# First block's attention: head pairs interleaved with the query projection and the output projection, a ring of score banks, rotary embedding by a lane shuffle

## The chip, the cores and the metric

The kernel runs on one core of a Trainium2 chip. The metric is device microseconds from start to end of one execution. Five engines work beside each other, each with an instruction stream of its own: PE (matrix products), DVE (vector work), ACT (scalar functions, one function table at a time), POOL and SP, which here issues nearly all DMAs. They meet through semaphores: an instruction waits until a counter has reached a number. TensorE's clock is granted by the chip at one of two levels, 1.2 or 2.4 GHz; a profile writes the granted clock as a share, 0.50 or 1.00.

## The reference

Two transformer blocks on 256 tokens of 1024 features, then a third of another kind and a last norm. The change touches the attention of the first block alone:

```
def rmsnorm(x, gain):  y = x * rsqrt(mean(x*x) + EPS);  return y * gain
def partial_rope(x, positions):          # on 16 of the 64 features of a head, half = 8
    rot = concat([x1*cos - x2*sin, x2*cos + x1*sin]);  return concat([rot, x[16:]])
def sliding_window_sink_attention(h, positions, w_qkv, q_gain, k_gain, sinks, w_o):
    q, k, v = split(h @ w_qkv)           # 16 query heads, 2 key/value heads, 64 features each
    q = partial_rope(rmsnorm(q, q_gain)); k = partial_rope(rmsnorm(k, k_gain))
    # each query sees the keys of the last 128 positions, and one sink logit per head
    p = softmax(concat([mask(q @ k.T * scale), sink]))[..., :-1]
    return (p @ v) @ w_o
...
mod = cond @ ada_w[i] + ada_b[i]         # sh1, sc1, g1, sh2, sc2, g2 of each layer
x = x + g1 * sliding_window_sink_attention(rmsnorm(x, norm1_g) * (1 + sc1) + sh1, ...)
x = x + g2 * swiglu(rmsnorm(x, norm2_g) * (1 + sc2) + sh2, w_gate, w_up, w_down)
```

## The kernel before

Activations lie transposed: 128 features on the partitions, 256 tokens along the row, eight such tiles for 1024 features. All weights come as *units* of 1 MB, each by two DMAs of 512 KB into one of four RAW buffers. ACT copies a unit to its high part (`high`, L668), DVE takes the rest (`low`, L1067), and PE multiplies three products for each piece of 128 by 128 weights: high by high, low by high, high by low (`three`, L1727 to L1729). A unit has 16 pieces, 48 matmuls. A buffer is loaded again when ACT and DVE have read it.

The modulation weights (`ada_w`) come as blocks of two 1 MB halves into ADA buffers. Blocks 0 to 10 are multiplied on PE (`ada_block`, 16 matmuls of a block at L1853); SP issues a half of a later block when PE has done with the buffer (L483). DVE turns the result (`ada_turn`, L1104 and L1106), PE adds up (`fold_reduce`) and DVE adds the bias (`fold_bias`). From block 11 on DVE sums the weights itself.

There is no scheduler: each engine's program is written out by hand, and the order in which a line stands is the order in which its engine comes to it. In the part in question:

- The query, key and value projections run first. For each of nine tiles ACT squares it and scales it by the gain (`qa_take`), PE sums the squares (L1886), and the rotary embedding is: DVE times cosine (L1389), PE multiplies by a rotation matrix (L2014), DVE times sine (L1393), DVE adds (L1397).
- Then a loop over eight pairs of heads. For pair b+2 PE computes scores (`sa_scores`, L2067 to L2071) into two PSUM banks of M; DVE takes row maxima (L1432 and the small L1446, L1448, L1451); ACT the exponentials (L858, four pieces) and that of the sink (L863); DVE divides (L1457 to L1463); PE turns the probabilities (L2081), both heads one after the other, each into a bank of its own; ACT copies the turned ones (L877); PE multiplies by the values (`sa_rows`, L2091 to L2095); ACT and DVE split the result into high and low (L868, L1470). Scores go by two sets of two banks, so scores b wait for the whole exponential b-2.
- Blocks 5, 6 and 7 stand between the query projection and the loop, blocks 8, 9 and 10 in it behind pairs 1, 3 and 5.
- The output projection (`group(U0["wo_a"], ...)`) follows the loop: four units. ACT's and DVE's split of units 1 to 3 stands behind the loop too.
- Then the feed-forward part. Its norm runs beside `first_group` (L1794 on), which multiplies the not yet normed X. ACT's order there is: per tile UH and the square (L688, L689), `high(base, 2)` for the third unit of the gate and up weights (L668), then the root (L693). DVE takes the reciprocal (L1173), PE spreads it (L1894), and what follows needs the spread.

Of the kernel before, what the change touches and what calls it, by code (L numbers as in the profile page):

```python
# [30 lines left out]
P = 128  # L31
# [63 lines left out]


# [34 lines left out]
KEPT = [("ident", P), ("cols", 8), ("sel", 32), ("ones", P), ("rot", P), ("blk", P), ("tneg", P), ("oneg", P)]  # L131
# [9 lines left out]
def constants():  # L141
# [6 lines left out]
    rot = np.zeros((P, P), np.float32)  # L148
    for base in (0, HD):
        for d in range(half):  # L150
            rot[base + d + half, base + d] = -1.0
            rot[base + d, base + d + half] = 1.0
    k[:, K0["rot"]:K0["rot"] + P] = rot
# [34 lines left out]
ROUND = 1.5 * 2.0 ** 23  # L188


def build(nc, a, out):
    ctx = ExitStack()
    with ctx:
# [37 lines left out]
        with s1:  # L231
# [15 lines left out]
            QSQ = sb("QSQ", [P, 2, T], F32, s1)  # L247
            QSTD = sb("QSTD", [P, 3, 16], F32, s1)
            QRS = sb("QRS", [P, 3, 16], F32, s1)
            QN = sb("QN", [P, 4, T], F32, s1)  # L250
# [61 lines left out]

        ON_SUMS = [AUX[:, 5, 32:34], AUX[:, 1, 0:2]]
# [37 lines left out]
        def mod(layer, chunk, i, n=1):  # L351
# [3 lines left out]
        IDENT, ROTM, BLK, ONES, TNEG, ONEG = (kc(n) for n in ("ident", "rot", "blk", "ones", "tneg", "oneg"))  # L355
# [29 lines left out]
        qa_sq, qa_gain, qa_ssq, qa_std, qa_rs, qa_spread, qa_n, qa_rot, qa_c, qa_t2, qa_q, ks_t, ks_ready, v_turn, v_turned, va_ready = (  # L385
            sem(n) for n in ("qa_sq", "qa_gain", "qa_ssq", "qa_std", "qa_rs", "qa_spread", "qa_n", "qa_rot", "qa_c", "qa_t2", "qa_q", "ks_t", "ks_ready", "v_turn", "v_turned", "va_ready"))
# [82 lines left out]
        def _(sp):  # L469
# [146 lines left out]
        def _(pool):  # L616
# [17 lines left out]

            for n in range(1, 5):
                square_sum(n)
# [19 lines left out]
        def _(act):  # L656
# [152 lines left out]
            def qa_take(i):  # L809
# [4 lines left out]
                if i >= 2:  # L814
                    act.wait_ge(qa_ssq, i - 1)
                act.activation(QSQ[:, i % 2, :], M[:, QA_PRODUCT[i], :], ACT.Square).then_inc(qa_sq, 1)
                if i >= 4:
                    act.wait_ge(qa_rot, i - 3)
                    act.wait_ge(qa_c, i - 3)
                rows = QA[:, 8, :] if i == 0 else QN[:, i % 4, :]  # L820
# [3 lines left out]
            def qa_roots(g):  # L824

                n = len(QA_GROUPS[g])
                act.wait_ge(qa_ssq, QA_GROUPS[g][-1] + 1)
                act.activation(QSTD[:, g, 0:4 * n], AUX[:, 2 * (g % 2), 0:4 * n], ACT.Sqrt, bias=cc(C_EPS)).then_inc(qa_std, 1)
# [14 lines left out]
            qa_roots(1)  # L843
            high(U0["wo_a"], 0)
            for i in range(5, 9):
                qa_take(i)
            qa_roots(2)
            act.preload_act_table(ACT.Exp)

            def sa_exp(b):  # L850
# [4 lines left out]
                for e in range(2):  # L855
                    for blk, lo, hi in ((0, 0, P), (1, P, 3 * P)):
                        root = 4 * (b % 4) + 2 * blk + e
                        act.activation(PR[:, b % 2, e, lo:hi], MB[:, 2 - 2 * (b % 2) + e, lo:hi], ACT.Exp,  # L858
# [10 lines left out]

            sa_exp(0)  # L870
            sa_exp(1)
            for b in range(8):
                for e in range(2):
                    act.wait_ge(sa_tr, 2 * b + e + 1)
                    if b >= 2:
                        act.wait_ge(sa_o, b - 1)
                    act.activation(PT[:, b % 2, e, :], AB4[:, e, 0:384], ACT.Copy).then_inc(sa_ptc, 1)  # L877
                if b > 0:
                    attn_high(b - 1)
                if b + 2 < 8:  # L880
                    sa_exp(b + 2)
            attn_high(7)
            for k in range(1, 4):
                high(U0["wo_a"], k)
# [174 lines left out]
        def _(dve):  # L1059
# [323 lines left out]
            def qa_rope(i):  # L1383
# [9 lines left out]
                dve.tensor_tensor(QT2[:, i % 2, :], AUX[:, 4, :], SIN[:, :], ALU.mult).then_inc(qa_t2, 1)  # L1393
# [19 lines left out]
            low(base, 4)  # L1413
            ada_turn(4)
            qa_group(1)
            ada_turn(5)
            low(U0["wo_a"], 0)
# [8 lines left out]
            def sa_max(b):  # L1426
# [4 lines left out]
                for blk, lo, hi in ((0, 0, P), (1, P, 3 * P)):  # L1431
                    dve.reduce_max(SM[:, p, 0, blk:4:2], MB[:, 2 - 2 * p:4 - 2 * p, lo:hi], AX_X).then_inc(sa_m, 1)  # L1432
                dve.wait_ge(sa_m, 2 * b + 2)
# [40 lines left out]
            qa_group(2)  # L1474
            ada_turn(6)
            sa_divide(0)
            sa_max(1)
            ada_turn(7)
            for b in range(8):
                if b + 1 < 8:  # L1480
                    sa_divide(b + 1)
                if b == 1:
                    qa_recip(2)
# [4 lines left out]
                if b in (0, 4):  # L1488
                    fold_bias(1 + b // 4)
                elif b in (1, 3, 5):  # L1490
                    ada_turn(8 + b // 2)
            attn_low(1, 7)
            for k in range(1, 4):
                low(U0["wo_a"], k)
            add_out("wo_a", 0, 0)

            def before_ffn_a():
                coefficients(1)
                add_out("wo_a", 0, 1)
            feed_forward(0, before_ffn_a)  # L1500
# [223 lines left out]
        def _(pe):  # L1724
# [263 lines left out]
            def qa_mean(i):  # L1988
# [3 lines left out]
                if i == first and g == 1:  # L1992
                    pe.wait_ge(vc_ready, ROW_TILES)
                if i == first and g == 2:
                    pe.wait_ge(qa_std, 1)
# [419 lines left out]
```

## Time and profile before

| | |
|---|---|
| three runs | 975.68, 979.61, 980.55 us, median 979.61 |
| profiled execution, first to last instruction | 976.8 us (the page gives no time around it) |
| PE busy | 937.0 us, 96% |
| DVE, ACT, POOL busy | 756.9, 484.8, 39.4 us |
| query projection, second unit's half, to the loop | 57.6 to 96 us of the span |
| loop over the head pairs | 96 to 131.5 us |
| output projection | 131.5 to about 156.3 us |
| `first_group` | from 156.30 us |

The rows further down are of this one execution. A timeline row gives the start, the busy time, engine, line, operation, out and in, and the number of instructions joined in it; a bracket tells how long the engine had been idle and what ended that. A window row gives each engine's busy time in a stretch, then the granted clock (PEclk) and the DMA's share and rate.

### The profile page before, as it was taken

Reading aid. Unit: us, or ns where it says so; the run is one execution under the profiler, and the core shown is the slowest. Engines: PE = TensorE matmul, PEld = TensorE weight load, DVE = VectorE, ACT = ScalarE, POOL = GpSimd, SP = SyncE. Lnnn points to the kernel's source line nnn. Section 1 sums busy time; section 2 is a strip of 40 time slices with the busy share of each in tenths; the row PEclk is TensorE's granted clock in tenths of the full one; section 3 lists DMA queues with packets and bytes.
Section 4 is the critical chain, followed back from the end, with each engine's and each line's share of the span. In section 5 each row is a group of like instructions: output and inputs, shape, how many; then the busy total and the mean of one; then the engine's idle time right before and its main releaser. Section 6 shows DMA issues by size and latency. Waiting matters only on the chain.

```text
span 976.8 us, 19474 instructions
## 1 busy us (share of the span) xinstructions
PE 937.0 (96%) x7691; PEld 878.8 (90%) x7691; DVE 756.9 (77%) x1118; ACT 484.8 (50%) x722; POOL 39.4 (4%) x58
## 2 busy tenths in 40 slices
PE   4798789999999999999999999999999999999997
PEld 1685479999999999988999999999988999999997
DVE  2637656998779989687699975999995699985832
ACT  3633656554423366654755443336665565443432
POOL 0400001000000010000100000003000100000001
PEclk9897989999999999999999999999999999999999
DMA  9967735799839978574159992997785259992911
GB/s 332 376 229 271 259 132 171 232 291 334 306 123 369 372 256 293 182 250 139 54 171 336 303 331 72 384 363 256 262 215 160 101 172 322 323 310 78 366 64 65
DMA packets 147474, 235.01 MB, mean 241 GB/s; under 512 B 6746, under 2 KB 78082, under 8 KB 147410
## 3 DMA queue, kind: packets, MB, share of 16 engines
q1 hardware_dynamic: 145296, 230.87, 68.8%
q0 software_dynamic: 1408, 2.62, 0.9%
q8 instruction: 43, 0.70, 0.3%
q10 hardware_dynamic: 706, 0.64, 0.3%
q14 instruction: 21, 0.17, 0.1%
HBM read 230.79 MB, written 1.05 MB: 237 GB/s over the span
## 4 chain that ended last, share of the span: by engine, by line
PE 83%; DVE 8%; ACT 3%; DMA 2%; issue 2%; POOL 1%; SPq 0%; DVEq 0%; ACTq 0%; POOLq 0%
PE M L1727 21%; PE M L1728 20%; PE M L1729 20%; DVE WL L1067 2%; DMA TMP<-in_x 2%; PE AUX L1886 2%; PE AUX L1853 1%; PE M L1745 1%; PE M L1747 1%; PE M L1751 1%; PE AUX L2314 1%; ACT PR L858 1%; POOL SQS L633 1%; PE AUX L1794 1%; PE AUX L1799 1%
## 5 line engine op out<-in xcount | busy, mean ns | idle before, releaser
L668 ACT ACTIVATE WH<-RAW 128x2048 fp32r<-128x2048 f32 x135 | 257.3, 1913 | 223.5 <-DMA RAW<-in_w_down 69.7
L1727 PE MATMUL M<-XH,WH 128*128 128x256 f32 x1264 | 361.9, 286 | 3.8 <-DVE XL L1353 2.8
L1728 PE MATMUL M<-XL,WH 128*128 128x256 f32 x1264 | 358.3, 283 | 0.0
L1729 PE MATMUL M<-XH,WL 128*128 128x256 f32 x1264 | 358.2, 283 | 0.0
L1067 DVE TENSOR_TENSOR WL<-RAW,WH 128x2048 fp32r<-128x2048 f32 x135 | 308.4, 2293 | 40.7 <-ACT WH L668 40.3
L1727 PEld LDWEIGHTS M<-XH,WH 128*128 128x128 f32 x1264 | 242.9, 192 | 6.7 <-issue 6.3
L1728 PEld LDWEIGHTS M<-XL,WH 128*128 128x128 f32 x1264 | 243.1, 192 | 0.3
L1729 PEld LDWEIGHTS M<-XH,WL 128*128 128x128 f32 x1264 | 243.0, 192 | 0.0
L1084 DVE SCALAR_TENSOR_TENSOR ACC<-ADA,COND,ACC 128x512 f32<-128x512 f32 x203 | 152.5, 751 | 7.0 <-DMA ADA<-in_ada_f_w 0.3
L1727 PE MATMUL M<-MH,WH 128*128 (+1 forms) x528 | 150.6, 285 | 1.2 <-DVE WL L1067 0.4
L1728 PE MATMUL M<-ML,WH 128*128 (+1 forms) x528 | 149.4, 283 | 0.0
L1729 PE MATMUL M<-MH,WL 128*128 (+1 forms) x528 | 149.3, 283 | 0.0
L1727 PEld LDWEIGHTS M<-MH,WH 128*128 128x128 f32 x528 | 101.2, 192 | 3.1 <-issue 3.0
L1728 PEld LDWEIGHTS M<-ML,WH 128*128 128x128 f32 x528 | 101.3, 192 | 0.0
L1729 PEld LDWEIGHTS M<-MH,WL 128*128 128x128 f32 x528 | 101.3, 192 | 0.0
L717 ACT ACTIVATE MH<-TMP 128x256 f32 (+1 forms) x66 | 24.8, 416 | 49.0 <-DVE TMP L1202 41.9
L1127 DVE SCALAR_TENSOR_TENSOR X<-M,MOD,X 128x256 f32<-128x256 f32 x48 | 20.5, 477 | 17.9 <-PE M L1729 17.9
L629 POOL TENSOR_TENSOR SQS<-TMP 128x256 f32<-128x256 f32 x6 | 4.7, 779 | 710.0 <-ACT TMP L689 707.8
L1115 DVE TENSOR_TENSOR MOD<-AUX,VC 128x16 f32<-128x16 f32 (+1 forms) x11 | 1.9, 172 | 35.0 <-PE AUX L1837 35.0
L711 ACT ACTIVATE TMP<-M 128x256 f32<-128x256 f32 x60 | 19.3, 373 | 19.2 <-PE M L1729 19.2
L1745 PE MATMUL M<-XH,WH 128*128 128x256 f32 x96 | 25.3, 294 | 0.0
L1211 DVE TENSOR_TENSOR ML<-TMP,MH 128x256 f32 (+1 forms) x66 | 24.8, 418 | 0.5 <-ACT MH L717 0.5
(316 smaller groups left out, 1254.5 us busy)
## 6 DMA issues: line engine op xcount, KB each, us to landing
ADA<-in_ada_w SPq DMA_DIRECT2D x68, 1024.0 KB, 6.0
RAW<-in_w_gate SPq DMA_DIRECT2D x44, 512.0 KB, 6.5
RAW<-in_w_up SPq DMA_DIRECT2D x44, 512.0 KB, 8.0
RAW<-in_w_down SPq DMA_DIRECT2D x44, 512.0 KB, 7.8
RAW<-in_w_ffn_in SPq DMA_DIRECT2D x44, 512.0 KB, 6.8
RAW<-in_wqkv_b SPq DMA_DIRECT2D x24, 512.0 KB, 5.1
RAW<-in_w_ffn_out SPq DMA_DIRECT2D x22, 512.0 KB, 7.2
RAW<-in_w_in SPq DMA_DIRECT2D x16, 512.0 KB, 6.9
```

The costliest lines, as they stand in the source:

```text
L668: act.activation(WH[:, s, :], RAW[:, s, :], ACT.Copy).then_inc(h_ready, 1)
L711: act.activation(TMP[:, 2 * g + n, :], M[:, 4 * g + n, :], ACT.Silu).then_inc(silu_ready, 1)
L717: act.activation(MHF[:, bass.ds((i * 4 + 2 * g + n) * T, T)], TMP[:, 4 + 2 * g + n, :], ACT.Copy).then_inc(midh_ready, 1)
L1067: dve.tensor_tensor(WL[:, s, :], RAW[:, s, :], WH[:, s, :], ALU.subtract).then_inc(l_ready, 1)
L1084: dve.scalar_tensor_tensor(out=acc, in0=w, scalar=scale, in1=acc, op0=ALU.mult, op1=ALU.add).then_inc(a_chain, 1)
L1127: dve.scalar_tensor_tensor(out=X[:, j, :], in0=M[:, j, :], scalar=mod(layer, chunk, j), in1=X[:, j, :], op0=ALU.mult, op1=ALU.add).then_in ...
L1211: dve.tensor_tensor(MLF[:, at], TMP[:, 4 + 2 * g + n, :], MHF[:, at], ALU.subtract).then_inc(mid_ready, 1)
L1727: pe.matmul(out_ap, wh, xh, start=start, stop=False, skip_group_check=True)
L1728: pe.matmul(out_ap, wh, xl, start=False, stop=False, skip_group_check=True)
L1729: return pe.matmul(out_ap, wl, xh, start=False, stop=stop, skip_group_check=True)
L1745: pe.matmul(M[:, tau, :], WH[:, s, cols], xh, start=first and q == 0 and tau % 2 == 0, stop=False, skip_group_check=True)
L1886: mm = pe.matmul(sums[:, n * m:n * m + n], squares[:, m * P:(m + 1) * P], columns, start=first and m == 0, stop=last, skip_group_check=True)
```

## The change

The two halves of the work around the loop move into it.

- Query projection: the pieces of its last two units are ordered by output tile. Scores 0 stand behind tile 2 (the third tile of query unit 3), scores 1 behind tile 4, and tiles 6 and 7 stand inside pair 0.
- Output projection, first half of the output features: `out_row(kt)` multiplies head pair kt by its 12 matmuls, five of them between the two turns of pairs 3 to 7, three behind the loop. The second half stays behind the loop as two units.
- Score banks: a ring of three single banks instead of two sets of two; scores b wait for the first half of the exponential b-1. Of turned probabilities there is one bank, so the second turn of a pair waits for ACT's copy of the first. In ACT's order a copy, `attn_high` of the pair before, a copy and then the exponential follow each other. The row maxima are four instructions instead of two.
- Rotary embedding: the rotation matmul goes, and with it a 64 KB constant; DVE shuffles lanes within groups of 32 (L1408 of the changed kernel) and the sign is put into the sine's table. That of tiles 5 to 8 moves into DVE's loop, ahead of the maxima of pairs 2 and 3.
- The second group's root: ACT adds EPS and POOL raises to the power -0.5, instead of root and reciprocal. The function table of the exponential is loaded once before the loop.
- Modulation: block 5 stands behind pair 0, 6 behind 2, 7 behind 3, 8 behind 5, block 9 behind `out_row(6)`, block 10 behind the last unit of the output projection. Loads on SP follow.
- ACT and DVE split units 0 and 1 of the output projection ahead of the loop or at its start, 2 and 3 at pairs 6 and 7.

PE's program at one head pair of the kernel before, in the loop's middle (KS, QA: keys and queries; PR, PT: probabilities, turned; ADA: modulation weights):

```order
L2067 MATMUL M<-KS,QA 128x128
L2067 MATMUL M<-QA 128x128
L2069 MATMUL M<-KS,QA 128x256
L2069 MATMUL M<-QA 128x256
L2071 MATMUL M<-MASKA,IDB 128x384 x2
L2081 MATMUL AUX<-CONST,PR 128x128 x6
L2091 MATMUL AUX<-PT,VA 64x128 x2
L2093 MATMUL AUX<-PT,VA 64x128 x2
L2095 MATMUL AUX<-PT,VA 64x128 x2
```

The same place on PE in the changed kernel, a pair with `out_row` (XH, XL: attention's result in two parts; WH, WL: the weights' parts):

```order
L2105 MATMUL M<-MASKA,IDB 128x384 x2
L2117 MATMUL AUX<-CONST,PR 128x128 x3
L1748 MATMUL M<-XH,WH 128x256
L1749 MATMUL M<-XL,WH 128x256
L1750 MATMUL M<-XH,WL 128x256
...
L2117 MATMUL AUX<-CONST,PR 128x128 x3
L2129 MATMUL AUX<-PT,VA 64x128 x2
L2131 MATMUL AUX<-PT,VA 64x128 x2
L2133 MATMUL AUX<-PT,VA 64x128 x2
L1874 MATMUL AUX<-ADA,COND 32x512 x8
```

Between the two turns there are now twelve matmuls of the output projection (four times the three shown), and in this pair the modulation block 7 follows.

DVE's program around a division in the kernel before, second and third pair:

```order
L1457 TENSOR_TENSOR SM<-RS_SUM,SM 128x4
L1459 RECIPROCAL SM<-SM 128x4
L1463 TENSOR_SCALAR PR<-PR,SM 128x128
L1463 TENSOR_SCALAR PR<-PR,SM 128x256
...
L1432 TENSOR_REDUCE SM<-M 128x2 x2
L1446 TENSOR_TENSOR SM<-SM,QRS 128x4
L1448 SCALAR_TENSOR_TENSOR SM<-SM,NSINK 128x4
```

DVE's program at the same place of the changed kernel, behind the division of pair 1 (QN: a tile of queries, QT: what is to be added to it):

```order
L1480 TENSOR_SCALAR PR<-PR,SM 128x256
L1405 TENSOR_TENSOR QA<-QN,COS 128x256
L1408 STREAM_SHUFFLE QT<-QN 128x256
L1410 TENSOR_TENSOR QT<-QT,SIN 128x256
L1414 TENSOR_TENSOR QA<-QA,QT 128x256
...
L1449 TENSOR_REDUCE SM<-M 128x1 x4
L1463 TENSOR_TENSOR SM<-SM,QRS 128x4
L1465 SCALAR_TENSOR_TENSOR SM<-SM,NSINK 128x4
```

Two embeddings now stand between the division and the maxima of pair 2, and two more in the next round.

SP's program in the kernel before, from the last units of the output projection to the first of the feed-forward part:

```order
L483 DMA ADA<-in_ada_w 128x4x512 x2
L499 DMA RAW<-in_wo_a 128x2x512 x2
L483 DMA ADA<-in_ada_w 128x4x512 x6
L507 DMA RAW<-in_w_gate 128x4x256
L508 DMA RAW<-in_w_up 128x4x256
L507 DMA RAW<-in_w_gate 128x4x256
L508 DMA RAW<-in_w_up 128x4x256
L483 DMA ADA<-in_ada_w 128x4x512
```

SP's program in the changed kernel, the same stretch:

```order
L485 DMA ADA<-in_ada_w 128x4x512 x2
L501 DMA RAW<-in_wo_a 128x2x512 x2
L485 DMA ADA<-in_ada_w 128x4x512 x8
L509 DMA RAW<-in_w_gate 128x4x256
L510 DMA RAW<-in_w_up 128x4x256
L509 DMA RAW<-in_w_gate 128x4x256
L510 DMA RAW<-in_w_up 128x4x256
L485 DMA ADA<-in_ada_w 128x4x512
```

The order is nearly the same; what a half waits for is not: the x8 are blocks 7 to 10, whose buffers PE now frees at pair 2 and later, up to the end of the attention, and the single half at the end waits for block 10, which now stands right before `first_group`.

The diff, cut to what the parts above speak of:

```
-KEPT = [("ident", P), ("cols", 8), ("sel", 32), ("ones", P), ("rot", P), ("blk", P), ...]
+KEPT = [("ident", P), ("cols", 8), ("sel", 32), ("ones", P), ("blk", P), ...]
+ADA_TURNS = {0: 5, 2: 6, 3: 7, 5: 8}
-        c[base:base + half, C_INVF] = inv
+        c[base:base + half, C_INVF] = -inv
+        SCORES = [AB4[:, 0, :], MB[:, 2, :], MB[:, 3, :]]
+        TURNED_P = AB4[:, 1, 0:3 * P]
...   SP
-            for k in range(4):
+            load_square(U0["wo_a"], 0, wo_a_src, 0)
+            for k in range(1, 4):
                 load_square(U0["wo_a"], k, wo_a_src, 512 * (k // 2))
-                ada_block(5 + k)
-            for b in range(9, 11):
+                ada_block(4 + k)
+            for b in range(8, 11):
                 ada_block(b)
...   POOL
+            pool.wait_ge(half_in, 1)
+            pool.wait_ge(qa_std, 3)
+            pool.tensor_tensor(QRS[:, 2, :], QSTD[:, 2, :], HALF_ROOT[:, :], ALU.pow).then_inc(qa_rs, 1)
...   ACT
             for b in range(8):
-                for e in range(2):
-                    ... copy of the turned probabilities (b, e)
+                turned_copy(b, 0)
                 if b > 0:
                     attn_high(b - 1)
+                else:
+                    qa_take(5)
+                    qa_take(6)
+                turned_copy(b, 1)
                 if b + 2 < 8:
                     sa_exp(b + 2)
+                else:
+                    high(U0["wo_a"], b - 4)
...   DVE
-                dve.wait_ge(qa_rot, i + 1)
-                dve.tensor_tensor(QT2[:, i % 2, :], AUX[:, 4, :], SIN[:, :], ALU.mult)
+                dve.stream_shuffle(QT2[:, i % 2, :], QN[:, i % 4, :], HALVES_SWAPPED)
+                dve.wait_ge(qa_sh, i + 1)
+                dve.tensor_tensor(QT2[:, i % 2, :], QT2[:, i % 2, :], SIN[:, :], ALU.mult)
...
+                if b < 2:
+                    for i in range(5 + 2 * b, 7 + 2 * b):
+                        qa_rope(i)
+                        qa_add(i)
                 if b + 2 < 8:
                     sa_max(b + 2)
                 if b > 0:
                     attn_low(1, b - 1)
...   PE
-                if b >= 2:
-                    pe.wait_ge(sa_p, 4 * b - 4)
+                if b >= 1:
+                    pe.wait_ge(sa_p, 4 * b - 2)
...
+            def out_row(kt):
+                k, q = kt // 4, kt % 4
+                for n in range(4):
+                    mm = three(M[:, n, :], WH[:, s, cols], WL[:, s, cols], *operand(kt), ...)
...
             for b in range(8):
                 if b + 2 < 8:
                     sa_scores(b + 2)
-                sa_turn(b)
+                sa_turn(b, 0)
+                if b == 0:
+                    query_tile(6)
+                    query_tile(7)
+                elif b >= 3:
+                    out_row(b - 3)
+                sa_turn(b, 1)
                 if b > 0:
                     sa_rows(b - 1)
+                if b in ADA_TURNS:
+                    ada_block(ADA_TURNS[b])
...
+            out_row(5)
             sa_rows(7)
-            group(U0["wo_a"], 0, 0, 0, 1)
-            group(U0["wo_a"], 1, 1)
+            out_row(6)
+            ada_block(9)
+            out_row(7)
+            unit(U0["wo_a"], 2, 0, last_tiles, range(0, 4), operand, True, False)
+            fold_reduce(2)
+            unit(U0["wo_a"], 3, 0, last_tiles, range(4, 8), operand, False, True)
+            ada_block(10)
             feed_forward(0)
```

## Rows read from the trace of the kernel before

**Rows 1.** The page's head.

```profile
span 976.8 us, 19474 instructions
```

**Rows 2.** Chain of waits in the loop: start, length (us), engine, tile and line.

```profile
113.63 0.22 ACT PR L858
...
115.90 0.17 DVE SM L1457
...
117.32 0.94 DVE SM L1432 x2
...
118.68 0.22 ACT PR L858
```

**Rows 3.** Windows: busy us (instructions) by engine, clock, DMA share, GB/s.

```profile
85.00:90.00 5.00, 4.02 (x16) 2.78 (x16) 3.27 (x9) 3.31 (x9) 0.00 (x0) 0.50 0.79 287
90.00:95.00 5.00, 5.00 (x26) 1.21 (x26) 3.03 (x12) 2.11 (x10) 0.00 (x0) 0.57 0.14 23
115.00:120.00 5.00, 3.19 (x38) 2.05 (x36) 3.18 (x13) 3.15 (x13) 0.00 (x0) 1.00 1.07 382
130.00:135.00 5.00, 4.98 (x28) 4.65 (x29) 1.59 (x2) 3.38 (x3) 0.00 (x0) 0.50 0.00 0
150.00:250.00 100.00, 100.00 (x836) 99.81 (x836) 88.90 (x122) 52.34 (x70) 3.16 (x4) 1.00 0.78 253
```

**Rows 4.** PE's timeline, from the end of the query projection to `first_group`.

```profile
62.84 2.28 PE L1886 MATMUL AUX<-CONST,QSQ 128*128 128x2 f32 x16
64.99 0.36 PE L1727 MATMUL M<-XH,WH 128*128 128x256 f32 x1
91.09 3.51 PE L1853 MATMUL AUX<-ADA,COND 128*32 128x512 f32 x16
96.66 0.37 PE L2067 MATMUL M<-QA 64*128 64x128 f32 x1
97.85 0.82 PE L2081 MATMUL AUX<-CONST,PR 128*128 128x128 f32 x6
99.41 1.06 PE L1853 MATMUL AUX<-ADA,COND 128*32 128x512 f32 x8
156.30 0.28 PE L1794 MATMUL AUX<-UH,WH 128*128 128x258 f32 x1
162.38 0.61 PE L1894 MATMUL AUX<-CONST,RSTD 128*128 128x128 f32 x4
```

**Rows 5.** DVE between 60 and 130 us, grouped by line and form: busy, mean ns.

```profile
L1104 DVE STREAM_TRANSPOSE ACC<-AUX 128x512 f32<-128x512 f32 x7 | 5.0, 710 | 3.0 <-PE AUX L1853 3.0
L1393 DVE TENSOR_TENSOR QT<-AUX,SIN 128x256 f32<-128x256 f32 x8 | 3.4, 424 | 12.1 <-PE AUX L2014 12.0
L1432 DVE TENSOR_REDUCE SM<-M 128x2 f32<-128x256 f32 x8 | 3.3, 412 | 0.8 <-PE M L2071 0.8
L1067 DVE TENSOR_TENSOR WL<-RAW,WH 128x2048 fp32r<-128x2048 f32 x1 | 2.3, 2284 | 0.0
```

**Rows 6.** Timelines of DVE (first row) and ACT.

```profile
61.23 0.43 DVE L1389 TENSOR_TENSOR QA<-QN,COS 128x256 f32<-128x256 f32 x1 [0.66 <-ACT QN L822]
88.24 0.46 ACT L858 ACTIVATE PR<-M,SM,QRS 128x128 f32<-128x128 f32 x1
115.69 0.87 ACT L877 ACTIVATE PT<-AUX 128x384 f32<-128x384 f32 x2
116.43 0.41 ACT L868 ACTIVATE XH<-AUX 128x256 fp32r<-128x256 f32 x1
123.74 0.46 ACT L858 ACTIVATE PR<-M,SM,QRS 128x128 f32<-128x128 f32 x1 [1.85 <-DVE SM L1448]
186.05 1.92 ACT L668 ACTIVATE WH<-RAW 128x2048 fp32r<-128x2048 f32 x1 [4.12 <-DMA RAW<-in_w_up]
```

**Rows 7.** SP's timeline, and POOL's group of its addition (busy, mean ns).

```profile
177.20 0.37 SPq L483 DMA_DIRECT2D ADA<-in_ada_w  x1
L629 POOL TENSOR_TENSOR SQS<-TMP 128x256 f32<-128x256 f32 x6 | 4.7, 779 | 710.0 <-ACT TMP L689 707.8
```

More of the change, by code:

```diff
@@ L188 @@
 ROUND = 1.5 * 2.0 ** 23
+HALVES_SWAPPED = [*range(ROT // 2, ROT), *range(ROT // 2), *range(ROT, 32)]
 def build(nc, a, out):
@@ L311, in build @@
         FIRST_BIAS = [AB4[:, 1:3, T], MB[:, 0:2, T]]
+        QA_SUMS = [AUX[:, 5, P + 16 * g:P + 16 * g + 16] for g in range(3)]
+        SCORES = [AB4[:, 0, :], MB[:, 2, :], MB[:, 3, :]]
+        TURNED_P = AB4[:, 1, 0:3 * P]
         ON_SUMS = [AUX[:, 5, 32:34], AUX[:, 1, 0:2]]
@@ L843, in _ @@
             qa_roots(1)
+            act.preload_act_table(ACT.Exp)
             high(U0["wo_a"], 0)
[L845 to L848, printed above, removed]
             def sa_exp(b):
@@ L1473, in _ @@
             sa_max(0)
-            qa_group(2)
-            ada_turn(6)
+            low(U0["wo_a"], 0)
+            sa_max(1)
             sa_divide(0)
-            sa_max(1)
-            ada_turn(7)
+            low(U0["wo_a"], 1)
             for b in range(8):
@@ L1487, in _ @@
                     attn_low(1, b - 1)
[L1488 to L1491, printed above, removed]
+                if b in ADA_TURNS:
+                    ada_turn(ADA_TURNS[b])
+                elif b == 4:
+                    fold_bias(1)
+                if b >= 6:
+                    low(U0["wo_a"], b - 4)
             attn_low(1, 7)
-            for k in range(1, 4):
-                low(U0["wo_a"], k)
+            ada_turn(9)
             add_out("wo_a", 0, 0)
+            fold_bias(2)
             def before_ffn_a():
@@ L2050, in _, with query_tile @@
             swap_keys()
[L2051 to L2055 removed]
+            def query_tile(c):
+                k, n = 3 + c // 4, c % 4
+                s = slot(base, k)
+                if n == 0:
+                    pe.wait_ge(l_ready, base + k + 1)
+                for q in range(4):
+                    cols = slice(q * 512 + n * P, q * 512 + n * P + P)
+                    mm = three(M[:, n, :], WH[:, s, cols], WL[:, s, cols], *operand(4 * (k - 3) + q),
+                               k == 3 and q == 0 and n % 2 == 0, k == 4 and q == 3)
+                if n == 3:
+                    mm.then_inc(w_used, 1)
+                elif k == 4 and n == 1:
+                    mm.then_inc(bank_done, 1)
+            def out_row(kt):
+                k, q = kt // 4, kt % 4
+                s = slot(U0["wo_a"], k)
+                if kt == 0:
+                    pe.wait_ge(qa_gain, 9)
+                if q == 0:
+                    pe.wait_ge(l_ready, U0["wo_a"] + k + 1)
+                pe.wait_ge(xin_ready, KT + kt + 1)
+                for n in range(4):
+                    cols = slice(q * 512 + n * P, q * 512 + n * P + P)
+                    mm = three(M[:, n, :], WH[:, s, cols], WL[:, s, cols], *operand(kt), kt == 0 and n % 2 == 0, kt == KT - 1)
+                    if kt == KT - 1 and n == 1:
+                        mm.then_inc(bank_done, 1)
+                if q == 3:
+                    mm.then_inc(w_used, 1)
             def sa_scores(b):
                 pair = []
[L2060 to L2061 removed]
+                if b >= 1:
+                    pe.wait_ge(sa_p, 4 * b - 2)
                 for e in range(2):
@@ L2064, in sa_scores @@
                     keys = QA[rows, 8, :] if e == b // 4 else KS[rows, :]
-                    pair.append((MB[:, 2 - 2 * (b % 2) + e, :], rows, keys))
+                    pair.append((SCORES[(2 * b + e) % 3], rows, keys))
                 for bank, rows, keys in pair:
@@ L2072, in sa_scores, with sa_turn @@
                 mm.then_inc(sa_s, 1)
-            def sa_turn(b):
-                for e in range(2):
-                    pe.wait_ge(sa_pn, 4 * b + 2 * e + 2)
-                    if b >= 1:
-                        pe.wait_ge(sa_ptc, 2 * (b - 1) + e + 1)
-                    for blk in range(3):
-                        cols = slice(blk * P, blk * P + P)
-                        mm = pe.transpose(AB4[:, e, cols], PR[:, b % 2, e, cols], IDENT)
-                    mm.then_inc(sa_tr, 1)
+            def sa_turn(b, e):
+                pe.wait_ge(sa_pn, 4 * b + 2 * e + 2)
+                if b == 0 and e == 0:
+                    pe.wait_ge(vc_ready, ROW_TILES)
+                else:
+                    pe.wait_ge(sa_ptc, 2 * b + e)
+                for blk in range(3):
+                    cols = slice(blk * P, blk * P + P)
+                    mm = pe.transpose(TURNED_P[:, cols], PR[:, b % 2, e, cols], IDENT)
+                mm.then_inc(sa_tr, 1)
             def sa_rows(b):
```

119 lines of the change are left out of this document (57 added, 62 removed).

## The prediction

> **What bounds the kernel now.** I read the chain of waits first, then the windows with the granted clock, then the timelines of PE, DVE, ACT and SP around the place of the change. The sum is made against the profiled span, 976.8 us [rows 1]; the page gives no time around it, so the difference found is laid on the median of the runs, 979.61.
>
> From 150 us on PE is the bound: in 150 to 250 us it is busy all 100 us at full clock, 836 matmuls, so 0.12 us each [rows 3]. Whatever brings `first_group` forward moves all that follows by as much, as long as weights come; whatever is lost after it is lost too. So the change is worth what it does to the start of `first_group`, 156.30 us, and to the spread of the norm's root, 162.38 us [rows 4], 6.1 us later.
>
> In the loop PE is not the bound. The chain goes exponential 113.63, division 115.90 (2.27 later), maxima 117.32 (1.42), next exponential 118.68 (1.36): 5.05 us a pair, on ACT and DVE alone [rows 2]. The clock is the other thing to see: half in 85 to 90 us, and 0.57 over 90 to 95, with PE busy all of those last 5 us; half again in 130 to 135 us with PE busy 4.98 of 5; but full in 115 to 120, where PE is busy 3.19 of 5 [rows 3]. Once down, it returns only some time after PE has become dense.
>
> **The start of the loop.** At 62.84 PE begins sixteen sums, which end at 64.99 [rows 4]; two query tiles stand before them in both kernels, so I take this time over. Then tile 2 (12 matmuls of 0.12, 1.44 us) and scores 0 (96.66 to 97.85, 1.19 us [rows 4]): 67.6. DVE meanwhile does four embeddings from 61.23 [rows 6]. One has now four instructions. A multiply of this shape is 0.42 busy [rows 5]; about 0.34 passes to the next start where nothing is waited for, 0.46 where the second needs the first. The shuffle has no row. Bounds: 0.3, under half of the 0.71 of the transpose twice as wide, and 0.71 itself [rows 5]. I take the 0.42 of the multiply, the nearest row in shape: 0.34 + 0.46 + 0.46 + 0.34 = 1.6 us, so four end at 67.6 too. By the low bound they end 0.5 sooner, by the high one 1.2 later. Maxima: four reductions, about 1.2 us by the 0.41 of the 256-wide one [rows 5], and 0.4 of small work. Exponential 0 at 69.2 against 88.24 [rows 6]: 19 us ahead.
>
> The Trainium skill, VectorE: DVE Perf Modes, section "The perf-mode tier table (the rule you actually need)", gives a shuffle about 2400 ns for 2048 elements at the plain rate whatever its permutation; an estimate from that is 0.30 us for 256, near the low bound, and would take 0.7 us off the six or so shuffles that the path waits for. No run here shows one, and the multiply's row stays in the sum.
>
> **What DVE then does in one piece.** Low of unit 0 (2.2), maxima 1 (1.75), division 0 (1.42), low of unit 1 (2.2), division 1 (1.42), embeddings 5 and 6 (3.2), maxima 2 (1.6): 13.8, so exponential 2 at 83.0. Another 2.27, division 2 (1.42), embeddings 7 and 8 (3.2), maxima 3 (1.6): exponential 3 at 91.5. Before it stood four cadences ahead of exponential 7 (123.74 [rows 6]), at 103.5. So of 19 us ahead 12.0 are left: the early start is eaten by work that is moved in front of the maxima.
>
> **The new cadence.** The score ring and the single turned bank chain the engines. From one exponential to the next: half of it (1.0, under half of 2.27), scores 1.2, first turn 0.4 (half of 0.82 [rows 4]), `out_row` 1.44, second turn 0.4, rows 0.8 (97.85 to 99.41 less the turns [rows 4]), ACT's `attn_high` of the pair before, which waits for these rows, 0.4 with its copy at 0.4 behind it (0.41 and half of 0.87 [rows 6]): 6.1 us against 5.05. Pair 4 has the means of tiles 5 to 8 or a fold in it rather than `out_row` everywhere, about 5.8. Pair 6 pays 2.0 more: the second half of block 7 is issued only when PE has done with block 6, one pair earlier, and lands about 7 to 8 us later (a half and a unit issued together land 8.85 after 177.20 [rows 6, 7]). So 5.8 + 6.1 + 8.1 + 6.1 = 26.1, exponential 7 at 117.6, 6.1 ahead.
>
> POOL's power is hidden if it takes less than about 2.3 us, the time from the sums of tiles 5 to 8 to maxima 4. Bounds: 0.78, POOL's addition of a tile sixteen times as wide [rows 7], and several us, since no power has a row. I take it as hidden; each us above 2.3 costs one.
>
> **Tail.** From exponential 7: the end of block 8 (1.1), turns, one `out_row` and rows of pair 6 (3.0), the same of pair 7 (3.0), `out_row` 5 and the last rows (2.2), `out_row` 6 (1.44), block 9 (1.85), `out_row` 7 (1.44), and 1.4 for hand-overs: 15.5. Then two units of 48 matmuls (11.5), a fold (0.25), block 10 (1.85): 13.6. `first_group` at 146.7, 9.6 us ahead at full clock. ACT's and DVE's splits of units 2 and 3 (1.9 and 2.3 us [rows 5, 6]) lie beside PE's pairs 6 and 7.
>
> **What is late next.** ACT's order in the norm is `high` of the third gate and up unit, then the root. That unit's load now stands on SP behind the first half of block 11, which waits until PE has done with block 10, and block 10 is now the last thing ahead of `first_group`, at 145.75. The same chain at 177.20 took 8.85 us from the half's issue to ACT's start (186.05 [rows 6, 7]). So ACT starts at 154.6, is done at 156.5, the spread follows at about 157: 10.3 us behind the start of `first_group` instead of 6.1. Loss 4.2, left 5.4. Bounds: no loss if DMA is free and fast, 6 if it isn't.
>
> **Clock.** PE now waits twice in a dense stretch: some 3.3 us for exponential 2, some 3.7 us where `attn_low` of pair 0 stands on DVE behind maxima 3. Before, the half clock of 85 to 90 us came with PE busy 4.02 of 5, so with less of a hole than these [rows 3]. I expect half clock again from there into the pairs that follow. At half the PE items of a pair (scores 1.2, turns 0.8, rows 0.8, means 1.4) cost as much again: about 4.0 in the first such pair, 4.2 in a further one with `out_row`, of which I take half, 2.1. The new hole in the first group costs 1.7 to 3.4 in the same way; I take 2.3. Sum 8.4.
>
> The Trainium skill, TensorE: Matmul & The Clock Gate, section "HAM oscillation — how this bites in real kernels", says that a kernel whose bursts of matmuls are short against the waits between them can fall to the slow clock again and again. The trace agrees in part: at 85 us yes, but at 115 to 120, with 3.19 of 5 us busy, the clock stood at 1.00 [rows 3].
>
> Net: 9.6 − 4.2 − 8.4 = −3.0, a loss of 3.0: 979.6 + 3.0, forecast 982.5. A measurement can't tell less than about 0.5% (4.9 us) from no change, so this is no change: 974.7 to 984.5.
>
> **Rivals.** (a) Slower. The clock stays at half through pairs 4 to 6 and the head of the first group, because each pair keeps a hole: 4.0 + 4.2 + 4.2 + 3.4 = 15.8 against the 5.4 left, +10.4, some 990; with one pair less 986. For it: the half clock lasted from 85 to about 94.3 (0.57 over 90 to 95 is 4.3 us at half) although PE was busy throughout the second part [rows 3]. Against: the pair at 115 to 120 ran at full clock with 36% of it idle [rows 3]. It decides from about 10.4 us of half-clock cost on (5.4 + 4.9). (b) Faster. The holes are too short, or `out_row` makes PE dense enough that the clock is back after one pair, cost 1.5, and the third unit lands a few us sooner (loss 2.0 instead of 4.2): 9.6 − 2.0 − 1.5 = 6.1 gained, 973.5. For it: PE has 1.44 us more work in each pair. Against: the waits before exponentials 2 and 3 follow from DVE's order alone. (c) The change doesn't shorten the loop because a new operation is dear: shuffle 0.71 (1.2 in the first four, 0.6 in each of two rounds, 2.4 in all) or a power of 4 us (1.7). 984.9 or more, and slower if the clock costs as much as forecast.
>
> **Chances.** Forecast 0.41, (a) 0.30, (b) 0.23, (c) 0.06. Faster by over 0.5% is (b), 0.23; slower is (a) and (c), 0.36; within is the forecast, 0.41. The forecast's own range is 977 to 985. The range reaches (b) at 972.5 and (a) at 990.
>
> **What would show it.** Right: exponential 0 near 69, 2 near 83, 3 near 91, then 6 us a pair; PEclk 0.5 somewhere in 80 to 105 us; `first_group` between 147 and 156; ACT's `high` in the norm ended by a DMA and 10 us from `first_group` to the spread. Wrong: a cadence under 5.5 us, PEclk 1.0 throughout (then b), PEclk 0.5 past 115 us (then a), shuffle rows far from 0.4 us, or a maximum of pair 4 ended by POOL (then c).

## The result: no gain, 0.3% slower

The changed kernel takes 981.89 us (median of 20 runs, 979.31 to 983.7) against 979.36 us of the kernel before (20 runs, 975.68 to 981.51): ratio 1.003, interval 1.0021 to 1.004. The profiled span is 978.4 us against 976.8 [rows 1]. The forecast was 982.5. The prediction counted anything within 0.5% as no change; with 20 runs on each side the 0.3% is clear of noise, and it is a loss.

The profile after shows the same pieces as before in other places. First ACT's timeline of the changed kernel: the first piece of exponentials 0, 2, 3, 4, 5, 6 and 7 (start, busy us, line, shapes; idle before and what ended it).

```profile
68.23 0.46 ACT L861 ACTIVATE PR<-AUX,SM,QRS 128x128 f32<-128x128 f32 x1 [1.18 <-DVE SM L1465]
82.20 0.46 ACT L861 ACTIVATE PR<-M,SM,QRS 128x128 f32<-128x128 f32 x1 [3.20 <-DVE SM L1465]
90.61 0.46 ACT L861 ACTIVATE PR<-AUX,SM,QRS 128x128 f32<-128x128 f32 x1 [1.27 <-DVE SM L1465]
101.44 0.46 ACT L861 ACTIVATE PR<-M,SM,QRS 128x128 f32<-128x128 f32 x1
108.03 0.46 ACT L861 ACTIVATE PR<-M,SM,QRS 128x128 f32<-128x128 f32 x1
116.15 0.46 ACT L861 ACTIVATE PR<-AUX,SM,QRS 128x128 f32<-128x128 f32 x1
122.25 0.46 ACT L861 ACTIVATE PR<-M,SM,QRS 128x128 f32<-128x128 f32 x1
```

The loop starts 20 us earlier than before, and its last exponential is only 1.5 us earlier (122.25 against 123.74 [rows 6]). Pairs 5 to 7 take 6.6, 8.1 and 6.1 us where they took 5.05 [rows 2]; pair 4 takes 10.8.

PE's timeline of the changed kernel: the modulation block ahead of the stage, the two holes of the loop, the wait for block 7's second half, the block ahead of `first_group`, its start, and the spread of the root.

```profile
56.41 1.92 PE L1874 MATMUL AUX<-ADA,COND 128*32 128x512 f32 x16
83.34 0.37 PE L2101 MATMUL AUX<-QA 64*128 64x128 f32 x1 [3.02 <-ACT PR L861]
91.17 3.58 PE L1907 MATMUL AUX<-CONST,QSQ 128*128 128x2 f32 x16 [2.64 <-DVE XL L1487]
110.21 1.06 PE L1874 MATMUL AUX<-ADA,COND 128*32 128x512 f32 x8 [1.59 <-DMA ADA<-in_ada_w]
150.27 1.92 PE L1874 MATMUL AUX<-ADA,COND 128*32 128x512 f32 x16
155.19 0.36 PE L1815 MATMUL AUX<-UH,WH 128*128 128x258 f32 x1 [3.00 <-ACT UH L694]
164.07 0.71 PE L1915 MATMUL AUX<-CONST,RSTD 128*128 128x128 f32 x4 [1.02 <-DVE RSTD L1189]
```

All PE work ahead of `first_group` is done at 152.1, 4.2 us before the old start of 156.30, but `first_group` then waits 3.0 us, and its spread comes 8.9 us behind its start instead of 6.1: 164.07 against 162.38 [rows 4]. From there on both kernels run the same dense PE work: 814.3 us from the spread to the end, against 814.4 before.

Windows of the changed kernel (busy us and instructions of PE, PEld, DVE, ACT, POOL; granted clock; DMA share, GB/s):

```profile
80.00:85.00 5.00, 1.98 (x17) 1.03 (x13) 3.49 (x14) 2.80 (x12) 0.00 (x0) 0.98 0.81 288
85.00:90.00 5.00, 2.48 (x16) 1.65 (x15) 4.86 (x18) 1.80 (x6) 0.00 (x0) 0.50 0.94 344
90.00:95.00 5.00, 3.83 (x18) 3.82 (x20) 2.36 (x11) 2.40 (x10) 0.00 (x0) 0.50 0.00 0
95.00:100.00 5.00, 4.33 (x24) 2.72 (x24) 1.64 (x7) 0.55 (x2) 2.94 (x1) 0.50 0.00 2
100.00:105.00 5.00, 5.00 (x41) 2.36 (x38) 2.02 (x7) 3.03 (x12) 0.00 (x0) 0.81 0.29 63
130.00:135.00 5.00, 5.00 (x54) 4.35 (x56) 3.25 (x3) 2.84 (x4) 0.00 (x0) 1.00 0.00 0
155.00:160.00 5.00, 4.81 (x28) 4.84 (x28) 4.45 (x8) 5.00 (x16) 3.25 (x4) 0.66 1.09 363
```

The clock is at half (1.2 GHz) from 85 to about 102 us, behind a stretch with PE busy 1.98 of 5 us, and once more for some 3.4 us in `first_group`, behind its 3.0 us wait. In exchange the half clock that stood at 130 to 135 us before [rows 3] is gone.

The moment of the fall is not fixed. In four of the runs below PE's program is the same up to that place, and there the clock fell first at about 83 us (first two units' loads early, and root first), 88 us (all four loads early) and 90 us (rows ahead of `out_row`). The price of the first pair is the same in all of them: exponential 4 comes 10.8 us behind exponential 3.

The chain of waits of the changed kernel ahead of the spread (start, length, what):

```profile
134.98 1.90 PE AUX L1874 x16
136.88 0.02 issue
136.89 0.37 SPq L485
...
138.62 2.46 SPq L509
141.08 0.04 issue
141.12 10.07 DMA RAW<-in_w_up
...
151.21 1.69 ACT WH L674
...
161.74 2.20 DVE WL L1083
163.94 0.09 DVE RSTD L1189
```

It runs from PE's block 9, which frees the buffer of block 10, over SP, which issues block 10 and only then the first two gate and up units, to the second unit's transfer (10.07 us), ACT's high part of it, the norm's table load and squares behind that, and DVE's low part, behind which the reciprocal stands. The third unit, which the forecast had as the late one, is not waited for here: ACT comes to its high part at 160.21 straight from the squares.

```profile
160.21 1.90 ACT L674 ACTIVATE WH<-RAW 128x2048 fp32r<-128x2048 f32 x1
```

Two new operations have rows now, DVE's shuffle and POOL's power:

```profile
60.41 0.45 DVE L1408 STREAM_SHUFFLE QT<-QN 128x256 f32<-128x256 f32 x1
95.21 2.94 POOL L640 TENSOR_TENSOR QRS<-QSTD,HALF_ROOT 128x16 f32<-128x16 f32 x1 [53.97 <-ACT QSTD L834]
```

### The profile page after: what moved, and what is told of

Same layout as the page of the kernel before. It is cut to its first block, busy times and chain, and to the rows that moved or that the text cites. A ratio compares the mean times of both kernels' runs of the same rounds, so it can differ in the third digit from the quotient of the medians.

```text
span 978.4 us, 19462 instructions
## 1 busy us (share of the span) xinstructions
PE 931.8 (95%) x7673; PEld 876.3 (90%) x7673; DVE 763.2 (78%) x1152; ACT 484.7 (50%) x722; POOL 42.6 (4%) x59
## 4 chain that ended last, share of the span: by engine, by line
PE 78%; DVE 9%; DMA 5%; ACT 3%; issue 2%; POOL 1%; SPq 1%; DVEq 0%; ACTq 0%; POOLq 0%
PE M L1748 20%; PE M L1749 19%; PE M L1750 19%; DVE WL L1083 2%; DMA TMP<-in_x 2%; DMA ADA<-in_ada_w 1%; PE AUX L1907 1%; DVE ACC L1100 1%; PE AUX L1874 1%; PE AUX L2376 1%; DMA RAW<-in_w_up 1%; DVE UL L1172 1%; PE M L1772 1%; PE M L1768 1%; PE M L1766 1%
## 5 line engine op out<-in xcount | busy, mean ns | idle before, releaser
L1748 PE MATMUL M<-XH,WH 128*128 128x256 f32 x1280 | 366.9, 287 | 3.5 <-DVE XL L1369 2.8
L1749 PE MATMUL M<-XL,WH 128*128 128x256 f32 x1280 | 363.2, 284 | 0.0
L1750 PE MATMUL M<-XH,WL 128*128 128x256 f32 x1280 | 363.1, 284 | 0.0
L1748 PEld LDWEIGHTS M<-XH,WH 128*128 128x128 f32 x1280 | 246.6, 193 | 6.7 <-issue 5.4
L1749 PEld LDWEIGHTS M<-XL,WH 128*128 128x128 f32 x1280 | 246.7, 193 | 0.1
L1750 PEld LDWEIGHTS M<-XH,WL 128*128 128x128 f32 x1280 | 246.6, 193 | 0.0
L1815 PE MATMUL AUX<-UH,WH 128*128 128x258 f32 x80 | 22.5, 302 | 3.0 <-ACT UH L694 3.0
```

The costliest lines, as they stand in the source:

```text
L1748: pe.matmul(out_ap, wh, xh, start=start, stop=False, skip_group_check=True)
L1749: pe.matmul(out_ap, wh, xl, start=False, stop=False, skip_group_check=True)
L1750: return pe.matmul(out_ap, wl, xh, start=False, stop=stop, skip_group_check=True)
L1815: pe.matmul(FIRST[m], WH[:, s, cols], UH[:, kt, :], start=kt == 0, stop=False, skip_group_check=True)
```

## The experiments

Ten kernels, all variants of the changed one. Ratios are against the kernel before; a step against the changed kernel is the difference of the medians, with the changed kernel at 981.89.

**First two units' loads early.** SP issues the first two gate and up units behind block 9:

```
             for b in range(8, 11):
                 ada_block(b)
+                if b == 9:
+                    for k in range(2):
+                        load_gate_up(0, U0["gu0"], k, 0)
```

> The changed kernel, with the loads of the first two gate and up units issued behind block 9 instead of behind block 10. Theory (the head of the feed-forward part waits for these loads, since block 10's halves now wait for PE at the end of the attention): first_group starts right behind block 10, about 152.2 us of the span instead of 155.2, without the 3.0 us wait; but the third unit still comes behind block 11 and holds the root, so the spread comes at about 162 instead of 164.1, and the time falls by about 2 us, to 980. Rival (the loads are bound by the transfer and not by when they are issued, or the clock is all of the loss): first_group still waits, 982.

Measured: 982.06 us, ratio 1.0031 (1.0013 to 1.0049), no gain. The wait did not go away, it moved. ACT's and PE's timelines of this run:

```profile
161.04 1.91 ACT L678 ACTIVATE WH<-RAW 128x2048 fp32r<-128x2048 f32 x1 [7.40 <-DMA RAW<-in_w_up]
```

```profile
152.25 0.39 PE L1819 MATMUL AUX<-UH,WH 128*128 128x258 f32 x1
163.36 1.22 PE L1919 MATMUL AUX<-CONST,RSTD 128*128 128x128 f32 x4 [4.76 <-DVE RSTD L1193]
```

`first_group` starts at 152.25 without a wait, as expected, but ACT waits 7.4 us for the third unit, which stands ahead of the root, and PE waits 4.8 us for the root. The expectation had the spread 1.4 us too early, and left out that the longer hole brings the half clock: 0.60 and 0.71 in the two 5 us windows from 160 to 170 us.

**All four loads early.** The third and fourth unit's loads stand ahead of block 11 as well:

```
+            for k in range(2, 4):
+                load_gate_up(0, U0["gu0"], k, 256)
```

> The same, and the third and fourth unit's loads ahead of block 11 too. Theory: first_group at 152.2 us and the spread 6.1 us behind it, as in the kernel before, at 158.4 instead of 164.1: 5.5 us less, about 976.5. If the third unit were not what holds the root, the time would be that of the run with two units ahead, 980; by the rival on transfers 982.

Measured: 975.29 us, ratio 0.9961 (0.9946 to 0.9977), 6.6 us less than the changed kernel. PE's spread in this run, with no wait in front of it:

```profile
158.53 0.61 PE L1921 MATMUL AUX<-CONST,RSTD 128*128 128x128 f32 x4
```

As the theory said, both pairs of units were late one behind the other; freeing one alone shows the other. With the waits the half clock in `first_group` is gone too (1.00 over 155 to 165 us).

**Root first.** The run with two early loads, with the root ahead of the third unit's high part in ACT's order, in this norm alone:

```
-                if base is not None:
+                if base is not None and n != 1:
                     high(base, 2)
...
+                    if n == 1 and j == 2:
+                        high(base, 2)
```

> The kernel with the first two units' loads early (982.1 us), and in the first feed-forward part's norm ACT takes the root and the spread's copy ahead of the third unit's high part, which then stands between the second and the third tile. Theory (the third unit held the root only because it stands ahead of it in ACT's order; PE needs its data only some 14 us behind the start of first_group): no load moves further, yet PE's wait of 4.8 us for the root goes, the spread comes 6.1 us behind the start at about 158.4, and the time is that of the run with four early loads, 975 to 976. Rival (the third unit is late for PE itself): PE waits for its low part at about 165 to 167 us instead, 978 or more.

Measured: 977.85 us, ratio 0.9983 (0.997 to 0.9997), 4.2 us less than with the two loads alone, though no load moved further. PE's waits in this run (engine, line, what for: us in all, times, longest):

```profile
PE M L1754 <- DVE TMP L1254: 0.9, 1, 0.9
PE M L1772 <- DVE WL L1089: 0.7, 1, 0.7
```

So the third unit held the root mostly by its place in ACT's order. Both views hold in part: the wait for the root is gone, and of the 2.6 us that are left against the run with four early loads 0.7 is PE's wait for the third unit's low part, the unit itself being late. Another 0.9 is a wait for DVE's products in the norm; where the rest goes is not shown.

**Filled holes.** 13 and 11 matmuls that nobody reads, behind pairs 0 and 1:

```
+            def filler(b, n):
+                pe.wait_ge(sa_p, 4 * b + 8)
+                for _ in range(n):
+                    pe.matmul(SCORES[2 * b][:, 0:P], IDENT, IDENT, start=True, stop=True, ...)
...
+                if b < 2:
+                    filler(b, 13 if b == 0 else 11)
```

> The changed kernel with 13 and 11 matmuls of 128x128 that nobody reads, placed on PE behind pair 0 and pair 1, where PE has holes of 3.0 and 2.6 us (results as before). Theory (the holes bring the half clock, and it costs the path): granted clock 1.00 from 80 to 103 us instead of 0.5, means and scores of pair 4 in 3.0 us instead of 5.7, exponential 4 near 97 us instead of 101.4, time 4 us less, about 978. Rival (the half clock lies beside waits of DVE and ACT and costs next to nothing): exponential 4 within 1 us of 101.4 and the time at 981 to 982.

Measured: 978.1 us, ratio 0.9996 (0.998 to 1.0012), 3.8 us less than the changed kernel. Two windows of this run, and ACT's start of exponential 4:

```profile
85.00:90.00 5.00, 3.92 (x37) 3.48 (x37) 4.86 (x18) 1.70 (x5) 0.00 (x0) 1.00 0.96 356
95.00:100.00 5.00, 4.69 (x45) 2.46 (x45) 2.62 (x11) 3.00 (x12) 1.56 (x1) 1.00 0.20 40
```

```profile
97.33 0.46 ACT L861 ACTIVATE PR<-M,SM,QRS 128x128 f32<-128x128 f32 x1
```

Added useless work makes the kernel faster, since it keeps the clock at 2.4 GHz. Exponential 3 starts at the same time (90.53 against 90.61), exponential 4 is 4.1 us earlier: the half clock was worth that. At exponential 5 it is 4.6 us (103.43 against 108.03). Then the wait for block 7, 2.7 us instead of 1.6, takes 1.1 back.

**Block 6 in the second hole.**

```
-ADA_TURNS = {0: 5, 2: 6, 3: 7, 5: 8}
+ADA_TURNS = {0: 5, 1: 6, 3: 7, 5: 8}
```

> The changed kernel with modulation block 6 behind pair 1 instead of pair 2, in PE's second hole. Theory (blocks lie on the path in the loop: 2.4 us for block 6, and 1.8 us of waiting for block 7, whose load is issued when block 6 is done): both leave the path, pairs 5 and 6 come 6.1 us apart, 2.5 to 4 us less, about 978.5. Rival (the load of block 6 lands only at about 91 us, so the block fills the hole too late and delays the means of pair 4): no gain, 981 to 982.

Measured: 980.2 us, ratio 1.0017 (0.9999 to 1.0034), 1.7 us less, which these runs can only just tell from nothing. The wait for block 7 is gone and exponentials 5, 6 and 7 come 6.1 us apart (110.14, 116.24, 122.34), where in the changed kernel exponential 6 came 8.1 us behind exponential 5. The first hole of 3.0 us is still there, yet the clock stays at 1.00 up to 90 us; it is at half from about 93 to 107 us instead:

```profile
95.00:100.00 5.00, 4.33 (x20) 2.93 (x20) 2.50 (x11) 0.77 (x2) 2.94 (x1) 0.50 0.46 173
100.00:105.00 5.00, 3.15 (x22) 2.08 (x20) 0.63 (x3) 2.83 (x11) 0.00 (x0) 0.50 0.00 0
```

Neither view was right as it stood: the load was in time, and most of what the moved block saved was lost to the clock.

**Early loads and filled holes together.** The edits of the second and the fourth run.

> The four loads issued early (minus 6.6 us against the changed kernel) and the 13 and 11 matmuls that nobody reads (minus 3.8) together. Theory (two losses at two places of PE's path, the half clock in the loop and the third unit's load in the norm): they add up, 10.4 us less than 981.9, 971.5, which is 8 us less than before and near the 9.6 us that the forecast gave first_group at full clock. Rival (the loads come earlier with the shorter loop, or the shorter loop makes them late again): only about 7 us less, 975.

Measured: 971.09 us, ratio 0.9924 (0.9909 to 0.9939), 10.8 us less than the changed kernel: the two losses add up (6.6 and 3.8). This is the best version found, 0.8% under the kernel before. DVE's timeline of this run shows the wait for POOL's power, which the half clock no longer hides:

```profile
96.72 0.16 DVE L1469 TENSOR_TENSOR SM<-SM,QRS 128x4 f32<-128x4 f32 x1 [1.13 <-POOL QRS L646]
```

**One hole filled.** The same with the 13 in the first hole only.

> The four loads early and only the 13 matmuls in the first hole, nothing in the second. Theory (each of the two holes alone can bring the half clock): the clock falls to half some us later, behind the second hole, and most of the loss is back: exponential 4 at 100 us or later, 974 to 975. Rival (it takes both holes): PEclk 1.00 throughout and 971.

Measured: 973.91 us, ratio 0.9946 (0.9927 to 0.9965). The clock falls at about 88 us, as the second hole begins, and 2.8 us come back. One hole is enough. Windows of this run:

```profile
85.00:90.00 5.00, 1.32 (x15) 0.94 (x15) 4.86 (x18) 1.64 (x5) 0.00 (x0) 0.80 0.91 339
90.00:95.00 5.00, 3.94 (x20) 3.96 (x22) 2.20 (x11) 2.45 (x10) 0.00 (x0) 0.50 0.01 2
```

**Block 6 as the second filling.** Early loads, 13 matmuls in the first hole, block 6 in the second.

> The early loads, 13 matmuls that nobody reads in the first hole, and block 6 in the second hole instead of the 11. Theory (block 6 moved alone gave only 1.5 us since the clock fell later, over pairs 4 and 5; with the first hole filled the clock holds): exponential 4 near 97 us, then 6.1 us a pair without the wait for block 7, exponential 7 near 115.3; 3 us less than the run with both fillers, 968.5. Rival (the emptier pairs bring the half clock all the same): PEclk under 0.9 between 95 and 110 us and 971 or more.

Measured: 972.73 us, ratio 0.9937 (0.9915 to 0.9958), no better than with both fillers. The rival held: the clock falls to half all the same, later, and once more in 115 to 120 us (0.66 over these 5 us):

```profile
90.00:95.00 5.00, 3.32 (x21) 3.33 (x22) 3.63 (x15) 2.45 (x10) 0.06 (x1) 0.75 1.01 356
95.00:100.00 5.00, 4.33 (x24) 2.72 (x24) 1.64 (x7) 0.49 (x1) 2.88 (x1) 0.50 0.23 84
```

**Rows ahead of `out_row`.**

```
-                elif b >= 3:
-                    out_row(b - 3)
                 sa_turn(b, 1)
                 if b > 0:
                     sa_rows(b - 1)
+                if b >= 3:
+                    out_row(b - 3)
```

> The changed kernel with out_row behind the rows of a pair instead of between its two turns. Theory (out_row's 1.44 us stand in the chain that ends with the next exponential): pairs with out_row take about 5.4 us instead of 6.1, since out_row then lies beside the next exponential's first half (1.0 us) and the turns wait 0.6 us for ACT's copy; four such pairs, 2.5 to 3 us less, 979. Rival (out_row only fills the wait for the copy of the first turn, and costs the chain the same at the other place): 6.0 us a pair and 981.5 to 982.

Measured: 981.82 us, ratio 1.0026 (1.0014 to 1.0037), no change. ACT's exponentials 6 and 7, and PE's wait for the copy of the turned probabilities:

```profile
117.28 0.46 ACT L861 ACTIVATE PR<-AUX,SM,QRS 128x128 f32<-128x128 f32 x1
122.81 0.46 ACT L861 ACTIVATE PR<-M,SM,QRS 128x128 f32<-128x128 f32 x1
```

```profile
PE AUX L2117 <- ACT PT L878: 5.0, 6, 1.2
```

The pair without a modulation block does shrink from 6.1 to 5.5 us. But from exponential 7 to block 9 it is now 15.1 us (to 137.95) instead of 12.7 (to 134.91): in the last pairs nothing stands between the turns, and PE waits for the copies, 5.0 us over the loop instead of 2.9. The gain is given back.

**Embeddings behind the maxima.** The four lines of `qa_rope` and `qa_add` behind `sa_max(b + 2)`.

> The changed kernel with the embeddings of tiles 5 to 8 behind the maxima of pairs 2 and 3 instead of ahead of them. Theory (the embeddings ahead of the maxima make PE's first hole): exponential 2 near 79 us instead of 82.2 and exponential 3 near 86 instead of 90.6, the first hole of 3.0 us is gone; but the means of pair 4 wait for attn_low of pair 0, which stays behind the embeddings, so the second hole stays or grows and pair 4 comes 1 to 1.5 us earlier; 1.5 us less without, 3 to 4 less if one hole alone doesn't bring the half clock. Rival (the maxima are not what PE waits for): no change, 982.

Measured: 981.47 us, ratio 1.0023 (1.0011 to 1.0035), nothing that can be told from no change. Exponentials 2 and 3 came at 79.02 and 86.08, as expected, but the two holes became one:

```profile
PE AUX L1907 <- DVE XL L1487: 5.5, 1, 5.5
```

Exponential 4 came 1.3 us earlier (100.13), as expected, but the next pair took 7.4 us instead of 6.6, and at exponential 7 0.3 us was left. The clock was at half from 85 to about 102 us, as in the changed kernel, so 2 us of that next pair lay in it instead of 0.5; that this is what took the gain is likely, but not shown.

## Why the prediction was right

Time 982.5 forecast, 981.89 measured. The mechanisms were those named: an early start that DVE's piece eats, a longer cadence, the half clock behind PE's holes, and loads that come late for the norm because block 10 moved. In the last the place was wrong, and that the sum came out so close is in part luck. A time of the changed profile is set against before as in the prediction; the program's own earlier part ran 1.2 us earlier in the profile after (block 4 at 56.41; in the kernel before at 57.59). That is no effect of the change: in the profiles of the variants, the same program up to there, block 4 starts between 55.72 and 57.93.

- *Start of the loop.* Exponential 0 at 69.2 forecast, 68.23 measured. The shuffle was taken at 0.42 us and takes 0.45. The estimate of 0.30 us from the Trainium skill, VectorE: DVE Perf Modes, section "The perf-mode tier table (the rule you actually need)", fell short. It scaled a time for 2048 elements down in proportion, and the rows spoke against that: DVE's TENSOR_TENSOR takes 2.28 us for 2048 elements and 0.42 for 256, not an eighth, 0.29 [rows 5].
- *DVE's piece ahead of pairs 2 and 3.* Exponential 2 at 83.0 forecast, 82.20 measured; 3 at 91.5, measured 90.61. Both are off by the 1.2 us of the earlier start and 0.3 to 0.4 us the other way.
- *Cadence.* 6.1 us forecast for a pair with `out_row`, 6.1 measured at full clock (116.15 to 122.25), and 8.1 in the pair with the wait for block 7, measured 8.1. Pair 4 was given 5.8 at full clock; the run with filled holes has 6.8, and 1.1 us of it is the wait for POOL's power, which was mis-sized.
- *Power.* It was taken as hidden under 2.3 us; it takes 2.94. In the changed kernel it is hidden only because the half clock stretches PE's scores beside it: it ends at 98.15, and DVE needs it at 98.37. With the clock held, DVE waits 1.13 us for it.
- *Clock in the loop.* 6.1 us forecast (4.0 and 2.1), 4.6 us measured at exponential 5 against the run with filled holes. The first pair's 4.0 was right (10.8 us against 6.8), the next pair lost 0.5 instead of 2.1: the clock came back at about 102 us, inside block 6. In the three runs that leave the loop as it is (two loads early, four loads early, root first) the next pair lost 1.4, 0.6 and 1.5 us, so this term differs from execution to execution.
- *The reading behind it.* The prediction set the half clock of 85 to 90 us in the kernel before beside PE busy 4.02 of 5 us [rows 3]. The fall came one window earlier, at about 84 us, with PE busy 3.75 of 5 and a longest wait of 1.25 us there; the half clock of 130 to 135 us began in the same way behind 125 to 130 us, with PE busy 2.22. Less of a hole than the changed kernel's did bring it, as the prediction said, but the row it named is already the result.

```profile
80.00:85.00 5.00, 3.75 (x27) 3.13 (x24) 3.94 (x13) 1.50 (x4) 0.00 (x0) 0.91 1.00 344
83.50 0.67 PE L2014 MATMUL AUX<-QN,CONST 128*128 128x256 f32 x2 [1.25 <-DVE QT L1393]
```

- *Tail.* 15.5 and 13.6 us forecast from exponential 7 to the end of block 10, together 29.1; measured 29.9 (122.25 to 152.1).
- *What is late next.* The place was wrong, the size about right. The forecast let `first_group` start at once and put all of the loss on the third unit, behind block 11. In the changed kernel the first two units, which stand behind block 10 in SP's order, are late first: 3.0 us of waiting at the start, and then DVE's low part of the second unit stands ahead of the reciprocal. From the start of `first_group` to the spread it is 8.9 us, not the 10 that were named as a sign, and ACT's high part of the third unit was not ended by a DMA. From the end of block 10 to the spread it is 12 us, against 10.3 plus 2.3 for the clock forecast; this nearness is luck. The 1.7 to 3.4 us for the clock in the first group stood beside no row; the profile has some 3.4 us at half clock there, so at most 1.7 us lost. The third unit was the next in line: it took over when the first two were moved, and ACT then came to it at 161.04, 9.5 us behind the 151.5 at which block 11 could be issued, where 8.85 was forecast.
- *The sum.* Its terms were off in ways that cancel. Without either loss, in the run with early loads and filled holes, `first_group` starts at 147.64 us, 8.7 ahead of 156.30, and 1.3 of that is the earlier start of that execution (block 4 at 56.33): 7.4 us gained where 9.6 was forecast, with the power's 1.1 and the tail's 0.8 us among what is missing. The clock in the loop took 4.6 instead of 6.1. The late units and the clock beside them took 5.9 (12.0 less 6.1) instead of 6.5. Together −3.1 against −3.0; the medians say −2.5.
- *Rivals.* (a) needed half clock past 115 us: it ended at 102. (b) needed a clock that cost only 1.5 us and early loads: the clock did come back after little more than one pair, but cost 4.6. The run with four early loads and the run with filled holes show that these two stood against it. (c) needed a shuffle of 0.71 us or a power of 4: they take 0.45 and 2.94.

With both losses taken away the changed kernel is 0.8% faster than the kernel before. The gain was spent at two places, in the clock behind PE's holes and on SP's queue. How much of the 0.8% is the change's own is not shown: the kernel before has half clock of its own (about 84 to 94 and 128 to 135 us), and no run filled its holes.

## What to carry to other kernels

When PE work is moved, look at what its end releases: here a modulation block that moved to the end of a stage took along the loads that are issued behind it in the same queue, those of the next stage with them (6.6 us). Work that started earlier left PE holes of 3.0 and 2.6 us, and the half clock behind them cost 4.6 us in the dense work that followed, so a wait taken away in one place should be followed to the next hole. Two late things in a row can show no gain when one is mended (982.06 us with two units early, 975.29 with four); mend both before calling either harmless.

## What was not expected of the hardware

- Half clock behind holes of this size was expected; that it can be avoided by 24 matmuls without use, for a gain of 3.8 us, was no part of the prediction. What separates a hole that costs the clock from one that doesn't stays open: in the run with block 6 and one filler the clock fell while PE was busy 3.32 of 5 us, in the kernel before it stood at 1.00 with 3.19 [rows 3]. Nor is it fixed by the program: PE came to the two holes by the same program in five profiles, whose starts differ by 2.1 us, and the clock fell anywhere from 83 to 90 us.
- POOL's power on 128x16 elements takes 2.94 us (3.07 with the holes filled), four times its addition of 128x256 (0.78 [rows 7]).
